# A hybrid encoder layer on eight cores: shorter key copies and paired classes in the dilated mixer, bf16 casts dealt out anew, an early load of U, and the one-hot weights on ScalarE

## The chip, the cores and the metric

One Trainium2 chip, 8 cores (cores 0 to 3 are one die, 4 to 7 the other). Each core computes one of the 8 sequences of the batch with the same program, and no core waits for another. The metric is the device time of the slowest core in microseconds.

## The reference

Per sequence (S = 2048 tokens, D = 1024):

```python
hn = rms_norm(h, g_mix)
c_q, c_kv, k_r, q_d, k_d, v_d = split(hn @ w_in)
o_mla = softmax(q k^T * scale) v                # 8 heads, 96-wide keys, 64-wide values
o_dil = sum over ((128,1), (512,4), (2048,16)) of softmaxed weights * banded_attention   # 8 heads of 64
h = h + concat(rms_norm(o_mla), rms_norm(o_dil)) @ w_out
h = h + peer_ffn(rms_norm(h))                   # 128 x 128 experts, 8 heads, top 16 of each
h = h + sigmoid(rms_norm(h) @ w_gate) * (p @ w_proj)
return rms_norm(h)
# peer_ffn: top-16 of s1 = q1.keys1 and of s2 = q2.keys2, top-16 of the sums, softmax g
#   a = gelu(x . u_tab[expert]);  y = sum over 128 picks of g * a * v_tab[expert]
```

## The kernel before, in words

The kernel never gathers experts. It computes H = gelu(U x) for all 16384 experts, multiplies it by a dense matrix of gates G (zero for experts that a token did not pick) and multiplies by V. G is made from one-hot vectors: a token has 128 picks, each with two indices and a weight, and G of the token is the product of two 128x128 one-hot matrices, one of them scaled by the weights.

Stages, in the order of the program:

- **Projection** (to about 212 us): four blocks of 512 tokens. TensorE makes the columns of `w_in`, ScalarE and VectorE the norms and rotations. Dilated queries and keys lie in `QdT` and `KdT`, two heads in 128 partitions. V goes through DRAM and comes back in two more orders (`V1`, `V2`; the loads of V2 are line L438).
- **Dilated mixer**: 8 heads, 10 units each, listed in `DILS`: two units of pattern "3", four of "2", four of "1". A unit is scores (`dscores`, TensorE), an exponential (ScalarE), a mask (VectorE) and `dpv` (TensorE), which adds into four PSUM banks, one for each block of 512 queries. When a block is complete, `dfin` takes a Ln and an Exp (ScalarE) and a product (VectorE) of 64x512. Keys must stand alone in 128 partitions with the other half zero: a head's keys are copied from `KdT` to `KP[hd % 2]` by a DMA of SP's queue, issued when head hd-2 has made its last scores.
- **Attention (MLA)**: 256 steps of 2 score matmuls, one exponential of 128x1024, 8 weighted matmuls. Beside blocks 1 to 3 stand the "tail" of the block before (norms, `w_out`) and the first part of the routing of block 0.
- **H steps and Y steps**: a list `ORDER` holds what stands where on all engines. Step `h` n is 8 matmuls of 128x512 (L881) with U tile n, and a gelu. Step `y` is 8 matmuls with V (L896). 32 h steps come first (call this the **front**), with the rest of routing 0 and the tail of block 3. Then 480 ticks of one h and one y, with the routing of block b+1 beside the H of block b, and the gated projection (`PLE`) of a finished block.
- **Routing** of a block of 512 tokens: 4 tiles of 128 tokens. For a tile `l1`, `l2`, `lk` are short VectorE operations that find the picks. `tr` transposes them into `T3` (indices and weights by token). 16 steps `oh` then make one-hots for 8 tokens each on VectorE: two compares of 128x1024 and, after the first has written, a product with the weights. Two buffers `OH`. After each `oh` stands `gm` of the step before: 8 matmuls of 128x128 (L868), four evictions of 128x256 by ScalarE (L949, a helper that all activations share) and, each fourth time, a DMA of 1 MB to DRAM (`gm<-s_all`) out of two buffers.
- **Casts**: the float32 tables of U and V become bf16 in DRAM through 128 DMAs of POOL's queue ("casts", 1 MB read and 0.5 MB written each), u and v in turns of 8. Cast c waits for cast c-8. A cast is issued on an event: 6 in the projection, 16 at every fifth dilated unit, 64 at every fourth attention step, 42 at h steps 0, 2, 4, ... The three casts of `w3` to `w16` (4 MB read each, L610) are issued in the dilated mixer. A u tile is needed at h steps 2c and 2c+1.
- The SP queue issues the loads in program order: at `x0`, after the last attention step, `xn` of blocks 0 and 1 and three U tiles. In the front, at the tail's last step, it stores h2 (2 MB) and xn (1 MB) and loads `Y` of blocks 0 and 1 (2 MB each); U tiles n+3 stand behind that.

L1201 is the helper of all VectorE tensor_tensor operations, L406 the one of SP's loads, L573 the one of POOL's.

## Time and profile before

| what | value |
|---|---|
| time, median of 3 runs | 3388.69 us (3382.08 to 3530.63) |
| profiled execution | 3379.25 us; its slowest core's span 3377.7 us |
| other cores of it | 3334.8 to 3377.4 us |
| busy in the span | TensorE 2734.3, VectorE 2022.7, ScalarE 1351.5 us |
| granted TensorE clock | 0.926 of full on the slowest core |

The span is that from the first to the last instruction of the slowest core (core 3), and all rows are of that core. A busy share is an average over stages with different limits, so the table of stretches in the first group is what to start with.

### The profile page before, as it was taken

How to read it: one execution, taken by the hardware profiler on the slowest of the kernel's cores; microseconds unless marked ns; L12 is line 12 of the kernel's file. 1: busy time of each engine (PE TensorE's matmuls, PEld its weight loads, DVE VectorE, ACT ScalarE, POOL GpSimd, SP SyncE). 2: the span in 40 equal slices, each digit the busy share in tenths (PEclk: the TensorE clock that was granted, in tenths of full speed). 3: DMA queues.
4: the chain of work that ended last, by engine and by line, in shares of the span. 5: the costliest groups of instructions: out<-in, count | busy, mean ns of one | idle time of the engine just before them, and what ended most of it. 6: DMA issues, size and time to landing. Idle time of an engine off the chain costs nothing.

```text
span 3377.7 us, 52976 instructions; the slowest of 8 cores (3334.8 to 3377.7 us)
## 1 busy us (share of the span) xinstructions
PE 2734.3 (81%) x16392; PEld 1318.4 (39%) x16392; DVE 2022.7 (60%) x5630; ACT 1351.5 (40%) x2523; POOL 79.5 (2%) x164
## 2 busy tenths in 40 slices
PE   6865777767544687787999998989899898999996
PEld 2335433333222233344444444434444443444442
DVE  5644513878564477788279788538888743232334
ACT  4556886777523223334224334322333432221222
POOL 1000000000000000000000000000000000000000
PEclk9987899989776899999999999999999999999998
DMA  8279597587569789876657777675777767665662
GB/s 178 57 170 120 104 119 175 104 157 157 149 164 156 217 207 206 195 196 176 209 162 205 196 192 191 177 209 175 187 203 191 186 180 209 192 183 184 182 181 69
DMA packets 290607, 580.20 MB, mean 172 GB/s; under 512 B 20448, under 2 KB 158048, under 8 KB 277088
## 3 DMA queue, kind: packets, MB, share of 16 engines
q1 hardware_dynamic: 149728, 426.92, 43.6%
q0 software_dynamic: 8512, 82.78, 18.2%
q10 hardware_dynamic: 132096, 67.11, 8.4%
q8 instruction: 142, 2.33, 0.3%
q14 instruction: 129, 1.06, 0.1%
HBM read 566.19 MB, written 164.63 MB: 216 GB/s over the span
## 4 chain that ended last, share of the span: by engine, by line
PE 48%; DVE 23%; DMA 11%; issue 9%; ACT 6%; SPq 1%; another core or an unknown queue 1%; DVEq 1%; ACTq 0%
PE p_all L881 17%; PE p_all L896 17%; DVE s_all L1201 14%; ACT s_all L949 6%; DMA gm<-s_all 5%; DMA s_all<-u 3%; PE p_all L868 2%; DMA s_all<-s_all 2%; PE p_all L653 2%; DVE s_all L1204 2%; PE p_all L910 2%; PE p_all L792 1%; DVE s_all L1407 1%; PE p_all L842 1%; DVE s_all L1403 1%
## 5 line engine op out<-in xcount | busy, mean ns | idle before, releaser
L949 ACT ACTIVATE s_all<-p_all 128x256 bf16<-128x256 f32 (+5 forms) x2196 | 1150.0, 578 | 1886.8 <-PE p_all L881 1060.0
L1201 DVE TENSOR_TENSOR s_all<-s_all 128x1024 bf16<-128x1024 bf16 (+7 forms) x1692 | 1112.4, 696 | 613.8 <-ACT s_all L949 432.4
L881 PE MATMUL p_all<-s_all 128*128 128x512 bf16 x4096 | 1020.2, 394 | 93.5 <-DMA s_all<-u 93.4
L896 PE MATMUL p_all<-s_all 128*128 128x512 bf16 x4096 | 969.2, 381 | 13.7 <-DVE s_all L1201 13.6
L881 PEld LDWEIGHTS p_all<-s_all 128*128 128x128 bf16 x4096 | 401.2, 101 | 565.9 <-issue 159.3
L896 PEld LDWEIGHTS p_all<-s_all 128*128 128x128 bf16 x4096 | 402.0, 98 | 506.8 <-issue 31.1
L1201 DVE TENSOR_TENSOR s_all<-s_all,p_all 128x512 f32<-128x512 f32 (+1 forms) x320 | 219.5, 686 | 469.5 <-PE p_all L896 403.6
L868 PE MATMUL p_all<-s_all 128*128 128x128 bf16 x2048 | 179.0, 228 | 206.4 <-DVE s_all L1201 138.3
L868 PEld LDWEIGHTS p_all<-s_all 128*128 128x128 bf16 x2048 | 140.3, 101 | 288.0 <-issue 255.6
L949 ACT ACTIVATE s_all<-s_all 128x512 f32<-128x512 f32 (+4 forms) x244 | 142.0, 593 | 126.8 <-DVE s_all L1201 105.9
L792 PE MATMUL p_all<-s_all 128*128 128x512 bf16 x512 | 162.8, 401 | 3.1 <-issue 1.8
L804 PE MATMUL p_all<-s_all 128*128 128x65 bf16 x2048 | 109.9, 198 | 67.4 <-ACT s_all L949 61.6
L804 PEld LDWEIGHTS p_all<-s_all 128*128 128x128 bf16 x2048 | 91.3, 101 | 158.0 <-issue 142.2
L1204 DVE SCALAR_TENSOR_TENSOR s_all<-s_all 128x512 bf16<-128x512 f32 (+2 forms) x164 | 113.7, 746 | 39.3 <-ACT s_all L949 38.1
L1201 DVE TENSOR_TENSOR s_all<-p_all,s_all 128x512 bf16<-128x512 f32 (+2 forms) x136 | 82.1, 625 | 80.9 <-PE p_all L781 53.7
L653 PE MATMUL p_all<-s_all 128*128 128x512 bf16 x448 | 108.7, 393 | 5.4 <-DVE s_all L1204 2.5
L910 PE MATMUL p_all<-s_all 128*128 128x512 bf16 x256 | 62.1, 386 | 18.5 <-DVE s_all L1204 12.0
L653 PEld LDWEIGHTS p_all<-s_all 128*128 128x128 bf16 x448 | 44.9, 101 | 68.3 <-issue 20.0
L828 PE MATMUL p_all<-s_all 128*128 128x512 bf16 x256 | 61.8, 388 | 11.5 <-DVE s_all L1201 5.6
L1407 DVE FIND_INDEX8 s_all<-s_all 128x8 uint32<-128x128 f32 x256 | 68.3, 285 | 0.0
L1409 DVE FIND_INDEX8 s_all<-s_all 128x8 uint32<-128x128 f32 x256 | 68.3, 285 | 0.0
L1403 DVE MATCH_REPLACE8 s_all<-s_all 128x128 f32<-128x128 f32 x256 | 67.7, 276 | 0.0
(102 smaller groups left out, 1202.7 us busy)
## 6 DMA issues: line engine op xcount, KB each, us to landing
s_all<-u SPq DMA_DIRECT2D x512, 256.0 KB, 4.3
s_all<-v SPq DMA_DIRECT2D x256, 512.0 KB, 5.8
gm<-s_all ACTq DMA_DIRECT2D x64, 1024.0 KB, 9.1
s_all<-gm SPq DMA_DIRECT2D x64, 1024.0 KB, 7.3
u<-peer_u POOLq DMA_DIRECT2D x64, 512.0 KB, 9.9
...
```

The costliest lines, as they stand in the source:

```text
L653: ins = h.matmul(pt, lhsT=wt[:, c, :], rhs=hnT[b % 2][:, c, :], start=c == 0, stop=c == 7)
L792: ins = h.matmul(sp[:, 512 * k:512 * k + 512], lhsT=KT[:, hd, 128 * kt:128 * kt + 128], rhs=qb_sb[n // 8 % 2], start=True, stop=True)
L804: ins = h.matmul(acc[:, q, 0:65], lhsT=Pr[n % 3][:, 512 * k + 128 * q:512 * k + 128 * q + 128], rhs=Vaug[:, kt, hd, :], start=kp == 0 and ...
L868: ins = h.matmul(pt[:, q, :], lhsT=o2[:, tp, :, t], rhs=o1[:, tp, :, t], start=True, stop=True)
L881: ins = h.matmul(pt, lhsT=Ub[n % 4][:, c, :], rhs=xn2[b % 2][:, c, :], start=c == 0, stop=c == 7)
L896: ins = h.matmul(pt, lhsT=Vb[k % 4][:, s, :], rhs=Aall[:, (G * 16 + s) % 32, :], start=s == 0, stop=s == 15)
L910: ins = h.matmul(pt, lhsT=wring[n % 4][:, c, :], rhs=xpT[:, c, :], start=c == 0, stop=c == 7)
L949: return h.activation(out=out, in_=in_, func=func, **kw)
L1201: return h.tensor_tensor(out=out, in0=in0, in1=in1, op=op)
L1204: return h.scalar_tensor_tensor(out=out, in0=in0, scalar=gcols[:, g:g + 1], in1=in1, op0=ALU.mult, op1=ALU.mult)
L1403: ins = h.match_replace(out=wk, in_to_replace=v[:, 0:8], in_values=s, imm_value=NEG)
L1407: ins = h.max_index(out=ix[:, 0:8], in_max=v[:, 0:8], in_values=s)
```

## The change

- **Dilated mixer.** VectorE copies the keys (`kcopy`, 64x2048) in place of the DMA: heads 0 and 1 ahead of the first unit, head hd+1 after the third mask of head hd. Pattern "1" is no longer cut by query block but by keys: a unit has 4 score matmuls of up to 256 columns where there were 16 of up to 64, and `dpv` spreads its 4 key tiles over all four banks. `DILS` is ordered so that banks 4 and 5 are done at unit 7 and banks 6 and 7 at unit 9; `dfin` then works on a pair of banks, 64x1024, twice a head where it was four times.
- **Casts.** 8 in the projection, 16 in the mixer, 64 in the attention; the last 40 at h steps 35, 37, 40, 42, ... to 132, none in the front. The casts of `w3` move to attention steps 4, 28 and 52, and the first `w_out` tiles are loaded at step 24.
- **U in the attention.** `x0` stands at attention step 247 and waits only for what its tiles overwrite.
- **One-hots.** One compare of 128x2048 makes both. For block 0 the product with the weights stays on VectorE. For blocks 1 to 3 it is done by ScalarE, 8 activations of 128x128 in place with a per-partition scale (`weight`), at the next `oh` of its order; `gm` then stands two steps behind and `OH` has three buffers.

```diff
-DILS = [("3", 0), ("2", 0), ("1", 0), ("2", 1), ("1", 1), ("3", 1), ("2", 2), ("1", 2), ("2", 3), ("1", 3)]
+DILS = [("3", 0), ("2", 0), ("2", 1), ("3", 1), ("1", 0), ("1", 1), ("1", 2), ("1", 3), ("2", 2), ("2", 3)]
+LAST = {("1", 3): 0, ("2", 3): 1}
...
+        lag = 2 if b else 1
+        if k >= lag:
+            out.append(("gm", i, k - lag))
...
+        if n == 247:
+            out.append(("x0",))
...
-        for hd in range(8):
-            if hd >= 2:
-                e.wait_ge(sig("DS"), 10 * (hd - 2) + 9)
-            hs = slice(64 * (hd % 2), 64 * (hd % 2) + 64)
-            load(f"kp{hd % 2}", hd, KP[hd % 2][hs, :], KdT[hs, hd // 2, :])
...
             elif kind == "x0":
-                e.wait_ge(sig("pv"), 255)
-                e.wait_ge(sig("onorm"), 31)
+                e.wait_ge(sig("S"), 215)
                 load_xn(0)
+                e.wait_ge(sig("qb"), (31,))
                 for n in range(3):
                     load_u(n)
+                e.wait_ge(sig("S"), 231)
                 load_xn(1)
...
         for n in range(256):
+            if n in (4, 28, 52):
+                g = n // 24
+                e.wait_ge(sig("S"), n)
+                load(f"w16{g}", 0, w16_d[8 * g:8 * g + 8], w3_d[8 * g:8 * g + 8])
...
-        for n in range(4 * TICKS):
-            if n % 2 == 0 and casts:
+        for n in range(34, 4 * TICKS):
+            if n % 5 in (0, 2) and casts:
                 e.wait_ge(sig("H"), n)
                 cast(1)
...
+        def weight(b, i, k):
+            o1 = OH[k % 3][:, 0]
+            e.wait_ge(sig("oh"), (b, i, k))
+            for n in range(4):
+                for t in range(2):
+                    x = 8 * k + 2 * n + t
+                    ins = act(o1[:, n, :, t], o1[:, n, :, t], AF.Identity, scale=T3f[:, x:x + 1])
+            sig("ohw").then_inc(ins, (b, i, k))
...
-            c = own.then_inc(tt(o1, io, tok(0), ALU.is_equal))
-            own.then_inc(tt(o2, io, tok(1), ALU.is_equal))
-            e.wait_ge_n(own, c)
-            sig("oh").then_inc(tt(o1, o1, tok(2), ALU.mult), (b, i, k))
+            io = iota2.unsqueeze(1).to_broadcast([128, 8, 128, 2])
+            tok = T3[:, k].rearrange("p x (n t) -> p (x n) t", t=2).unsqueeze(2).to_broadcast([128, 8, 128, 2])
+            c = sig("oh").then_inc(tt(oh.rearrange("p x n i t -> p (x n) i t"), io, tok, ALU.is_equal), (b, i, k))
+            if b == 0:
+                w = T3w[:, 8 * k:8 * k + 8].rearrange("p (n t) -> p n t", t=2).unsqueeze(2).to_broadcast([128, 4, 128, 2])
+                e.wait_ge_n(sig("oh"), c)
+                sig("ohv").then_inc(tt(oh[:, 0], oh[:, 0], w, ALU.mult), (b, i, k))
```

ScalarE in the first dilated head. Rows of 128 partitions are exponentials of a unit, two rows of 64 partitions are the Ln and the Exp of one `dfin`. Before:

```order
L949 ACTIVATE s_all<-p_all 128x1024
L949 ACTIVATE s_all<-p_all 64x512
L949 ACTIVATE s_all<-s_all 64x512
L949 ACTIVATE s_all<-p_all 128x896
L949 ACTIVATE s_all<-p_all 128x992
L949 ACTIVATE s_all<-p_all 64x512
L949 ACTIVATE s_all<-s_all 64x512
L949 ACTIVATE s_all<-p_all 128x896
L949 ACTIVATE s_all<-p_all 128x992
```

The same place after the change:

```order
L955 ACTIVATE s_all<-p_all 128x896 x2
L955 ACTIVATE s_all<-p_all 128x1024
L955 ACTIVATE s_all<-p_all 64x1024
L955 ACTIVATE s_all<-s_all 64x1024
L955 ACTIVATE s_all<-p_all 128x896 x2
L955 ACTIVATE s_all<-p_all 64x1024
L955 ACTIVATE s_all<-s_all 64x1024
L955 ACTIVATE s_all<-p_all 128x1024
```

The Ln and Exp pairs are half as many and twice as wide.

SP's queue from the store of the tail of block 2 to the tail of block 3. `xb` is the load of x for block 3's tail, the three `u16` behind `xn` are the U tiles of `x0`. Before:

```order
L406 DMA xn<-s_all 128x4096
L406 DMA s_all<-xb 128x4096
L406 DMA s_all<-xn 128x4096
L406 DMA s_all<-u16 128x1024 x3
L406 DMA s_all<-xn 128x4096
L406 DMA s_all<-u16 128x1024 x8
```

After:

```order
L411 DMA xn<-s_all 128x4096
L411 DMA s_all<-xn 128x4096
L411 DMA s_all<-u16 128x1024 x3
L411 DMA s_all<-xn 128x4096
L411 DMA s_all<-xb 128x4096
L411 DMA s_all<-u16 128x1024 x8
```

The loads of `x0` now stand ahead of that of x.

ScalarE where the last 16 `oh` steps of block 1's routing stand close together. 128x512 is a gelu, 128x16x16 an eviction of `gm`. Before:

```order
L949 ACTIVATE s_all<-p_all 128x512
L949 ACTIVATE s_all<-p_all 128x16x16 x8
L949 ACTIVATE s_all<-p_all 128x512
L949 ACTIVATE s_all<-p_all 128x16x16 x4
L1133 DMA gm<-s_all 128x16x256
L949 ACTIVATE s_all<-p_all 128x16x16 x4
L949 ACTIVATE s_all<-p_all 128x512
```

After; 128x128 x8 is one `weight`:

```order
L955 ACTIVATE s_all<-p_all 128x512
L955 ACTIVATE s_all<-p_all 128x16x16 x4
L955 ACTIVATE s_all<-s_all 128x128 x8
L955 ACTIVATE s_all<-p_all 128x16x16 x4
L955 ACTIVATE s_all<-s_all 128x128 x8
L955 ACTIVATE s_all<-p_all 128x512
L955 ACTIVATE s_all<-p_all 128x16x16 x4
L955 ACTIVATE s_all<-s_all 128x128 x8
L955 ACTIVATE s_all<-p_all 128x16x16 x4
L1163 DMA gm<-s_all 128x16x256
```

Two weights and two evictions now stand between two gelus, where two evictions stood.

## Rows read from the trace of the kernel before

**Rows 1.** Stretches: us, busy of PE, PEld, DVE, ACT, POOL, clock, DMA share, GB/s.

```profile
233.00:386.00 153.00, 96.54 (x1536) 82.77 (x1536) 73.96 (x111) 113.46 (x144) 9.29 (x19) 0.83 0.84 108
...
411.00:856.00 445.00, 321.85 (x3211) 163.83 (x3211) 251.79 (x870) 330.05 (x464) 31.13 (x64) 0.92 0.81 146
...
975.00:1147.00 172.00, 63.98 (x358) 30.49 (x356) 80.82 (x204) 44.50 (x128) 8.87 (x18) 0.66 0.91 186
...
1170.00:1555.00 385.00, 314.66 (x1686) 148.23 (x1685) 306.59 (x1103) 125.16 (x297) 12.65 (x26) 0.94 0.81 197
1555.00:1610.00 55.00, 42.46 (x284) 22.63 (x283) 44.58 (x72) 26.63 (x80) 0.00 (x0) 0.94 0.70 197
...
1658.00:2232.00 574.00, 525.47 (x2786) 249.83 (x2785) 421.00 (x1269) 201.72 (x456) 0.56 (x1) 0.97 0.69 185
```

**Rows 2.** Groups of instructions by shape, 212 to 400 us: busy, mean ns, idle before.

```profile
L949 ACT ACTIVATE s_all<-s_all 64x512 f32<-64x512 f32 x32 | 20.1, 628 | 2.9
...
L949 ACT ACTIVATE s_all<-p_all 64x512 f32<-64x512 f32 x32 | 18.9, 591 | 1.1 <-PE p_all L741 0.4
...
L949 ACT ACTIVATE s_all<-p_all 128x1024 bf16<-128x1024 f32 x16 | 16.4, 1023 | 46.8 <-PE p_all L700 46.2
...
L700 PE MATMUL p_all<-s_all 128*128 128x128 bf16 x128 | 13.5, 260 | 52.6 <-DMA s_all<-s_all 39.1 <-ACT s_all L949 8.9 <-issue 4.6
```

**Rows 3.** SP's copies of the keys: count, first and last issue, time to landing.

```profile
L406 SPq DMA_DIRECT2D s_all<-s_all x8: 461/462/1768, 221.0 to 347.8; - x8
...
DMA to landing us min/median/max: 10.7/20.8/27.0
```

**Rows 4.** The four loads of V2: first and last issue, time to landing.

```profile
L438 SPq DMA_DIRECT2D s_all<-vd x4: 2683/3062/7559, 204.4 to 213.3; - x4
...
DMA to landing us min/median/max: 18.3/18.7/19.2
```

**Rows 5.** The chain that ended last, front: start, us, what.

```profile
855.51 12.12 DMA s_all<-u
...
975.11 44.80 DMA s_all<-u
```

**Rows 6.** TensorE in order of time, front: start, us, what, idle before.

```profile
1020.04 3.57 PE L881 MATMUL p_all<-s_all 128*128 128x512 bf16 x8 [35.72 <-DMA s_all<-u]
1045.53 3.24 PE L881 MATMUL p_all<-s_all 128*128 128x512 bf16 x8 [21.92 <-DMA s_all<-u]
...
1123.56 1.14 PE L868 MATMUL p_all<-s_all 128*128 128x128 bf16 x8 [11.10 <-ACT s_all L949]
```

**Rows 7.** POOL's queue in order of time, front.

```profile
983.15 0.56 POOL L573 DMA_DIRECT2D s_all<-wpp  x1 [134.97 <-DMA h<-s_all]
...
985.21 3.08 POOL L573 DMA_DIRECT2D v<-peer_v  x6
```

**Rows 8.** Two stretches of 16 h steps, 68 to 84 and 88 to 104 (columns as rows 1).

```profile
1365.00:1452.00 87.00, 67.53 (x377) 32.02 (x375) 68.91 (x245) 30.63 (x76) 3.90 (x8) 0.92 0.94 202
...
1474.00:1549.00 75.00, 64.86 (x365) 31.03 (x363) 69.66 (x250) 28.46 (x72) 0.00 (x0) 0.98 0.64 190
```

**Rows 9.** ScalarE by shape, whole span.

```profile
L949 ACT ACTIVATE s_all<-p_all 128x256 bf16<-128x256 f32 x1024 | 311.7, 391 | 369.3 <-PE p_all L868 330.8 <-DMA gm<-s_all 36.3
...
L949 ACT ACTIVATE s_all<-p_all,s_all 128x512 bf16<-128x512 bf16 x16 | 10.2, 695 | 0.3 <-PE p_all L814 0.3
...
L949 ACT ACTIVATE s_all<-s_all 128x128 f32<-128x128 f32 x16 | 5.0, 313 | 16.7 <-DVE s_all L1201 16.6
```

**Rows 10.** One `oh` and one eviction of `gm`, in order of time.

```profile
2098.28 1.21 ACT L949 ACTIVATE s_all<-p_all 128x256 bf16<-128x256 f32 x4 [1.36 <-PE p_all L868]
2098.52 1.89 DVE L1201 TENSOR_TENSOR s_all<-s_all 128x1024 bf16<-128x1024 bf16 x3 [0.39 <-PE p_all L868]
```

**Rows 11.** By shape, 1680 to 2260 us.

```profile
L868 PE MATMUL p_all<-s_all 128*128 128x128 bf16 x512 | 41.7, 222 | 29.8 <-DVE s_all L1201 25.5 <-ACT s_all L949 4.2
...
L1201 DVE TENSOR_TENSOR s_all<-s_all 128x2048 bf16<-128x2048 bf16 x20 | 24.4, 1222 | 1.6 <-DVE s_all L1201 0.5
```

157 lines of the change are left out of this document (92 added, 65 removed).

## The prediction, made before the changed kernel was run

> **What bounds the kernel now.** I read the table of stretches first, since the shares of the whole span hide four different limits, and then in each stage the wait that ends last. In the dilated mixer (233 to 386 us) TensorE is busy 96.5 of 153 us and ScalarE 113.5 [rows 1], and what TensorE's first matmul of a head waits for is the key copy by DMA, 39.1 us in all [rows 2]. That copy is issued one head ahead and takes a median of 20.8 us to land, up to 27.0 [rows 3], while a head's own work is 14.5 us of ScalarE (worked out below), so the copy sets the pace. The attention (411 to 856 us) is bound by ScalarE, 330 of 445 us [rows 1]. In the front the stretch 975 to 1147 us has TensorE busy 64.0 and VectorE 80.8 of 172 us at a DMA share of 0.91 and a clock of 0.66 [rows 1]: nobody computes, all wait for transfers. The chain of waits names a U load of 44.80 us there and one of 12.12 us right after the attention [rows 5], and TensorE's own rows show idle stretches of 35.72 and 21.92 us for U tiles and one of 11.10 us for ScalarE, which sat behind a store of gates [rows 6]. POOL tells why: it was held 134.97 us by the store of h2 and then let casts go at once, six of v among them [rows 7], up to the eight that may be in flight; they share the DMA engines with the U tiles. In the ticks beside routing 1 (1170 to 1555 us, 73 ticks) VectorE is busy 306.6 of 385 us and DMA 0.81; beside routing 2 TensorE is busy 525.5 of 574 us [rows 1], and what it waits for is the one-hots of VectorE, 25.5 us [rows 11].
>
> **The mixer.** The key copy goes to VectorE. No row shows a 64x2048 copy; the row of a two-source operation of 2048 bf16 columns takes 1.22 us [rows 11], which I take as its upper end, and a quarter of that as the lower. One per head lies beside VectorE's 74 of 153 busy us [rows 1], so it costs nothing as long as ScalarE sets the pace; with VectorE full it would be 8 x 1.22 = 10 us. What is late next is ScalarE. Per head it made ten exponentials of about 0.96 us (1.02 for the full ones) and four pairs of 0.59 + 0.63 us: 14.5 us. Now the pairs are two of about 1.02 + 1.06 (the 1024-wide row [rows 2], plus what the 64x512 from SBUF takes over the one from PSUM): 13.8 us. The score matmuls of pattern "1", 16 of 64 columns to 4 of 256, are not on the path. Eight heads at 14.3 us, which leaves 0.5 us for restarts, and 3 us of tail are 117 us where 153 stood. The start gains little: keys are ready at about 214 us, but the second unit's `dpv` needs V2, whose last load is issued at 213.3 and lands 19.2 us later [rows 4], at 232.5; four exponentials fit before it, 4 us. Sum **-40 us** (ends -25, if the copies also hid a slow restart of TensorE, and -50).
>
> **The attention.** The casts of `w3` move here. They read 12 MB in the first 75 us, where casts already keep the DMA share high (0.81 over the stage [rows 1]). The exponentials wait for no transfer; the `w_out` tiles and the queue behind them may. I take **+8 us** (0 to +20). For block 0 the one-hots are one compare of 1.22 us and, after its write, a product; three operations took 1.89 us [rows 10], so this is +0.1 us each, 2 us in all, inside that number.
>
> **The front.** (1) `x0` is issued before the attention ends, so the 12.12 us for the first U tile go: -12. (2) No cast is in flight. Behind the tail's store TensorE still waits, since 7 MB (h2, xn, two Y) stand ahead of the next U tile in SP's queue. Eight casts that read 8 MB shared the 44.80 us; by bytes 7 of 15 parts would be left, 21 us, and I take 26, so of the idle 35.72 about 17 stay: -18. The 21.92 us go with the casts: -22. (3) A store of gates landed so late that ScalarE and TensorE stood 11.10 us [rows 6]; with half the traffic -8. (4) VectorE's 80.8 us of work in the 172 us [rows 1] stay and do not become the bound: 172 - 48 = 124. One product more per 41 `oh` steps: +2. Sum **-58 us** (ends -35 and -80).
> What the trace shows of the transfers is told; the Trainium skill's DMA: Bandwidth & Descriptors (Queues, rings and completion order) says that each engine takes turns between the queues at the grain of a packet. By that rule a U tile alone on its queue would need half of its 44.80 us, -22 where I have -18; the trace agrees in kind, as the load was slow only beside POOL's burst.
>
> **The ticks beside routing 1.** Two things act against each other. VectorE loses 1.89 - 1.22 = 0.67 us per `oh`, 48 steps in the 73 ticks: 32 us of its 306.6. But casts run through ticks 34 to 134 at 0.4 per tick where 0.5 per tick ran to tick 82. Sixteen ticks took 87 us with casts at a DMA share of 0.94 and 75 us without at 0.64 [rows 8], so a cast costs 12/8 = 1.5 us of tick time. Before, 26 casts stood in these ticks; now 28 of 40. That is +3 us, against up to -32: I take **-20 us** (ends -60 and +25). Another 8 casts fall where ticks ran at TensorE's own pace, at 0.5 to 1 us each, and 4 in the dense ticks: **+8 us**.
>
> **ScalarE's weights.** No row shows a 128x128 activation from and to bf16 with a scale of its own per partition, eight in a row. The row of 128x128 from SBUF takes 313 ns; four of 128x256 take 1.21 us together where one takes 0.391, so they follow each other after 273 ns, and 128 columns less are 105 ns less (from 1023 and 391 ns) [rows 2, 9, 10]. Lower end: 168 ns each. A scale from SBUF adds about 94 ns (695 ns against 601 interpolated for 512 columns [rows 9]); with that and 25 ns for SBUF it is 290 ns, my value; upper end 313 + 94 = 407 ns, no overlap. Per `oh` 2.3 us (1.4 to 3.3). ScalarE has room on average: 201.7 of 574 us plus 64 x 2.3 = 147 is 61% [rows 1]. It has none where sixteen `oh` stand close, two per tick: 2 x (2.3 + 1.21) + 0.6 for the gelu + waits is 8 us per tick, where 9 ticks took 55 us [rows 1]. So routing 1 pays **+10 us** there, routings 2 and 3, with 1.5 per tick, +7 each. Behind each weight stand the evictions and the gelus on ScalarE, and TensorE's next-but-one h step waits for a gelu; two steps of lag for `gm` cover a late weight, not a late gelu.
>
> **The ticks beside routings 2 and 3.** TensorE's waits for one-hots, 25.5 us each [rows 11], and the matmuls at half clock after them (0.97 of full granted there), mostly go, since VectorE gives up 64 x 0.67 = 43 us: -23, and +7 from above: **-16 us each**, -32 in two (ends -80 and +30).
>
> **Sum.** -40 + 8 - 58 - 20 + 8 + 10 - 32 = -124 on the profiled 3379.25 us: 3255. The median of the runs shown is 9 us above the profiled one, and another median would fall between: I say **3260 us**, with 3220 to 3300 as its own range. A measurement of this kernel can tell about 2% (68 us) from no change.
>
> **The rivals.** (A) The forecast, 0.5. (B) The relief is larger: the mixer -48, the front -75, each routing stretch loses all its waits for VectorE (-45, -30, -30), weights at 1.4 us. That is -48 - 75 - 105 + 8 = -220, 3159, and 3164 with the 5 us added above. For it speaks that a stall of TensorE costs twice, by the clock of 0.66 after it [rows 1]; against it the DMA share. 0.15. (C) DMA becomes the bound of the ticks: with all else 10% quicker the cast ticks cannot follow, since 0.94 was already reached [rows 8]. Then the 73 ticks lose 25 instead of gaining 20, and the ticks behind lose 15 instead of 8: +52, 3312. 0.14. (D) Weights at 3.3 us: dense places +25 and twice +17, the relief elsewhere halved: +70, 3330. 0.1. (E) The compare of 2048 columns runs at one column per cycle, 2.2 us, and the change doesn't do what it says on VectorE: +0.3 us per `oh` against now and +1 in block 0, +85 on the forecast, 3345. The row of the same width at 1.22 us speaks against it [rows 11]. 0.06. (F) Slower: ScalarE, which takes its queue in order, sets the pace of all three routing stretches. It waits for a compare, then does the weights, and gelus stand behind. The forecast has a stretch at 574 - 16 = 558 us; to lose the 124 us each must become 599, which is 397 us of ScalarE above the 202 of now, over 64 blocks: from 6.2 us per `oh` the kernel is no faster, and at 7 us a stretch is 650 and the kernel 3379 + 3 x 51 = 3532. That is over twice my price; 0.05.
> The Trainium skill's ScalarE: Activation LUTs (Rules for kernel authors) says that a multiplication belongs on VectorE, not on ScalarE. By its rule the step is a loss, and by prices it is: 2.3 us against 0.67 saved. It is rival F if that time lies on the path; ScalarE's 35% busy in that stretch says that most of it does not.
>
> **How the numbers follow.** A, B and C stand below 3321 us (2% under 3388.69), D and E above it by a little, F far above. Faster by over 2%: 0.5 + 0.15 + 0.12 of C + 0.05 of D + 0.03 = 0.85. Within 2%: 0.11. Slower: 0.04. The range leaves out F, most of E and a part of B and D: **3170 to 3330**.
>
> **What would show it.** In the mixer: first matmuls of a head that wait for VectorE or nobody, and a stage of about 115 us. In the front: no cast between its first and last h step, a first U wait under 3 us, one of 15 to 20 us behind the store of h2, the first y 60 us sooner after the first h. In the ticks: a `weight` of 2.3 us, ScalarE at 60%, waits of L868's matmuls for VectorE nearly gone and for ScalarE instead where the steps are dense; ticks of 5.0 us beside routing 1. It would be wrong if ScalarE's weights hold gelus back in the loose places too, if a cast still costs more than 2 us of tick, or if the mixer finds a new wait in its pairs of banks (unit "3" of the next head needs them back).

## The result, and the profile after

The changed kernel is **1.0% slower**: the ratio of its time to that of the kernel before is 1.0097 (95% interval 1.0069 to 1.0125), with 3414, 3415 and 3422 us against 3382, 3382 and 3389 us for three executions of each. Run again, it gave 1.0107 (1.0069 to 1.0145). The forecast was 3260 us (3255 by its sum, and 5 us for the median). A difference of 1% lies within the 2% that the prediction called "no change", and it gave that outcome 0.11. The first profile of the changed kernel is from an execution in which all eight cores had a lower granted clock (0.825 to 0.861) and took 3450 to 3646 us, so every row and sum of it below is from the second one (slowest core 3405.3 us, all eight between 3382.8 and 3405.3, clock 0.919 to 0.925).

To find where the time went, I took the start of each step (attention step n by its weighted matmuls, dense step n by its h matmuls) from the first weight load of TensorE that belongs to it, on each core, and the median of the eight cores. The mixer ends with the first weight load of the value products behind it. All values are us.

| stretch | before | changed | w3 in mixer | weights on VectorE | both | both, two compares |
|---|---|---|---|---|---|---|
| first scores of the mixer, at | 233.5 | 214.6 | 214.6 | 214.6 | 214.9 | 213.6 |
| first product with V2, at | 238.3 | 227.5 | 227.8 | 227.8 | 227.9 | 226.2 |
| mixer, from its first scores | 154.5 | 136.0 | 144.3 | 136.7 | 145.8 | 144.7 |
| attention, steps 0 to 76 | 95.1 | 99.1 | 97.5 | 100.2 | 96.4 | 95.9 |
| attention, steps 76 to 104 | 68.4 | 133.4 | 71.5 | 130.0 | 69.8 | 69.6 |
| attention, steps 104 to 255 | 275.4 | 278.9 | 280.9 | 278.4 | 277.7 | 280.6 |
| its end to dense step 32 | 312.2 | 265.2 | 261.2 | 265.9 | 267.6 | 264.9 |
| dense 32 to 64 | 161.3 | 160.7 | 161.0 | 161.9 | 162.0 | 160.2 |
| dense 64 to 104 | 218.8 | 199.2 | 207.9 | 204.5 | 205.8 | 206.9 |
| dense 104 to 128 | 109.2 | 133.3 | 133.2 | 117.5 | 116.2 | 116.4 |
| dense 128 to 256 | 574.2 | 600.9 | 601.0 | 594.0 | 593.6 | 589.5 |
| dense 256 to 384 | 580.0 | 593.9 | 595.8 | 587.6 | 585.4 | 580.5 |
| dense 384 to the end | 559.4 | 556.9 | 555.3 | 557.2 | 556.3 | 556.8 |

The first two columns are the result. The mixer ends 37.4 us sooner (388.5 to 351.1): its first scores stand 18.9 us sooner and it is 18.5 us shorter, though it now holds a wait for V2. The front gained 47.0 us. The attention gave back 72.5 (4.0 + 65.0 + 3.5), and the routing stretches 24.1, 26.7 and 13.9.

The stretches of the slowest core of the changed kernel, which answer to [rows 1] (columns as there): the mixer, the attention, steps 16 to 24 of the front, steps 32 to 104, the dense place 104 to 114, and steps 128 to 256.

```profile
230.00:352.00 122.00, 89.00 (x1127) 71.78 (x1126) 73.73 (x101) 106.51 (x112) 7.80 (x16) 0.85 0.41 72
372.00:887.00 515.00, 330.49 (x3211) 166.79 (x3211) 251.93 (x843) 330.79 (x466) 32.62 (x67) 0.86 0.88 139
1002.00:1062.00 60.00, 27.52 (x143) 12.90 (x141) 37.03 (x128) 19.28 (x51) 1.10 (x2) 0.72 0.79 217
1152.00:1521.00 369.00, 310.17 (x1641) 145.84 (x1640) 269.27 (x1002) 220.29 (x648) 13.63 (x28) 0.94 0.85 203
1521.00:1605.00 84.00, 55.65 (x328) 28.21 (x327) 39.51 (x45) 72.67 (x246) 1.94 (x4) 0.86 0.72 186
1655.00:2253.00 598.00, 534.47 (x2788) 252.71 (x2786) 379.71 (x1141) 341.97 (x972) 1.53 (x3) 0.95 0.63 183
```

Read ScalarE's busy time (the fourth pair of numbers) and the DMA share (the last number but one) of each line. In the mixer ScalarE is now busy 106.5 of 122 us, so it sets the pace, and the DMA share fell from 0.84 to **0.41**: the engines that move data are more than half idle there. In the attention ScalarE has the same 330 us as in [rows 1], spread over 515 us instead of 445. In the dense place ScalarE is busy 72.7 of 84 us; [rows 1] has 26.6 of 55.

Where the attention lost its time, the waits between 480 and 607 us say (engine, line, what it waited for: us in total, times, longest):

```profile
DVE s_all L1231 <- PE p_all L834: 74.3, 6, 30.2
ACT s_all L955 <- PE p_all L798: 71.5, 12, 28.7
...
PE p_all L834 <- DMA s_all<-w: 58.1, 3, 26.1
```

VectorE and ScalarE wait for TensorE, and TensorE's `w_out` matmul (L834) waits for a piece of `w`: 58.1 us in three waits. All else in the list follows from that. The rows of the tile `w` tell why: three copies of `w3` by POOL between 379.0 and 433.5 us, and a piece that took 110.5 us from issue to landing (the median of all 96 is 3.2).

```profile
L411 SPq DMA_DIRECT2D s_all<-w x96: 319/320/2071, 406.8 to 3372.2; - x96
L576 POOL DMA_DIRECT2D w<-w x3: 503/503/503, 379.0 to 433.5; - x3
...
  PE p_all L834: 58.1, 3
  PE p_all L848: 13.3, 1
...
DMA to landing us min/median/max: 2.4/3.2/110.5
```

The mixer's groups by shape, 208 to 360 us, answer to [rows 2]:

```profile
L1231 DVE TENSOR_TENSOR s_all<-s_all,p_all 64x1024 bf16<-64x1024 f32 x16 | 19.5, 1219 | 19.8 <-ACT s_all L955 19.8
...
L737 PE MATMUL p_all<-s_all 128*128 128x192 bf16 x64 | 18.3, 286 | 10.5 <-DMA s_all<-vd 8.5 <-DVE s_all L1231 2.0
...
L955 ACT ACTIVATE s_all<-s_all 64x1024 f32<-64x1024 f32 x16 | 16.9, 1054 | 1.5
...
L955 ACT ACTIVATE s_all<-p_all 64x1024 f32<-64x1024 f32 x16 | 16.3, 1021 | 0.4
...
L703 PE MATMUL p_all<-s_all 128*128 128x128 bf16 x128 | 13.8, 267 | 4.6 <-DVE s_all L1329 4.6
```

The first matmuls of a head waited 39.1 us for the DMA in [rows 2]; now 4.6 us for VectorE's copy (L1329), all of it ahead of the first head. A copy takes 0.69 us, inside the forecast's 0.3 to 1.2. The Ln and the Exp of a pair cost 1.02 + 1.05 us, as forecast. V2 is the new late one at the start, 8.5 us. TensorE in order of time (start, us, what, idle before):

```profile
215.83 1.04 PE L703 MATMUL p_all<-s_all 128*128 128x128 bf16 x8 [4.63 <-DVE s_all L1329]
...
229.55 0.91 PE L737 MATMUL p_all<-s_all 128*128 128x192 bf16 x4 [8.47 <-DMA s_all<-vd]
```

Steps 128 to 256 by shape answer to [rows 11]:

```profile
L955 ACT ACTIVATE s_all<-s_all 128x128 bf16<-128x128 bf16 x512 | 158.8, 433 | 23.6 <-DVE s_all L1231 22.0 <-ACT s_all L955 1.6
L1231 DVE TENSOR_TENSOR s_all<-s_all 128x2048 bf16<-128x2048 bf16 x84 | 102.1, 1221 | 7.3 <-PE p_all L874 1.3 <-DVE s_all L1449 0.9 <-DVE s_all L1231 0.9
...
L874 PE MATMUL p_all<-s_all 128*128 128x128 bf16 x512 | 44.8, 228 | 38.6 <-ACT s_all L955 38.3
```

The weights are 512 activations in 158.8 us, so **2.48 us per one-hot** (forecast 2.3). VectorE no longer makes TensorE wait for one-hots (25.5 us in [rows 11]); ScalarE does, for 38.3 us. The wait was replaced, and the new one is longer.

### The profile page after: what moved, and what is told of

The parts are those of the page before. It is cut to its first block, busy times and chain, and to the rows that moved or that the text cites. A ratio compares the mean times of both kernels' runs of the same rounds, so it can differ in the third digit from the quotient of the medians.

```text
span 3646.1 us, 52906 instructions; the slowest of 8 cores (3450.5 to 3646.1 us)
## 1 busy us (share of the span) xinstructions
PE 2996.7 (82%) x15720; PEld 1385.3 (38%) x16008; DVE 1901.2 (52%) x5174; ACT 1775.3 (49%) x4043; POOL 79.8 (2%) x164
## 4 chain that ended last, share of the span: by engine, by line
PE 58%; DVE 14%; ACT 10%; DMA 8%; issue 6%; another core or an unknown queue 2%; SPq 1%; ACTq 1%; DVEq 0%
PE p_all L887 22%; PE p_all L902 22%; ACT s_all L955 10%; DVE s_all L1231 8%; DMA s_all<-u 3%; DMA gm<-s_all 3%; PE p_all L874 2%; PE p_all L916 2%; PE p_all L657 2%; DVE s_all L1234 2%; PE p_all L848 1%; PE p_all L798 1%; PE p_all L834 1%; DVE s_all L1449 1%
## 5 line engine op out<-in xcount | busy, mean ns | idle before, releaser
L1231 DVE TENSOR_TENSOR s_all<-s_all 128x1024 bf16<-128x1024 bf16 (+10 forms) x1244 | 986.9, 811 | 682.7 <-ACT s_all L955 555.0
L887 PE MATMUL p_all<-s_all 128*128 128x512 bf16 x3986 | 1128.4, 431 | 56.3 <-DMA s_all<-u 45.0
L902 PE MATMUL p_all<-s_all 128*128 128x512 bf16 x4001 | 1095.9, 420 | 21.1 <-DVE s_all L1231 13.7
L955 ACT ACTIVATE s_all<-s_all 128x128 bf16<-128x128 bf16 (+3 forms) x1764 | 614.7, 459 | 182.5 <-DVE s_all L1231 154.0
L902 PEld LDWEIGHTS p_all<-s_all 128*128 128x128 bf16 x4096 | 433.1, 106 | 609.2 <-issue 461.0
L887 PEld LDWEIGHTS p_all<-s_all 128*128 128x128 bf16 x4096 | 430.1, 108 | 609.0 <-issue 479.1
L874 PE MATMUL p_all<-s_all 128*128 128x128 bf16 x2048 | 191.6, 235 | 217.4 <-ACT s_all L955 160.8
L874 PEld LDWEIGHTS p_all<-s_all 128*128 128x128 bf16 x2048 | 148.2, 104 | 301.9 <-issue 285.0
L798 PE MATMUL p_all<-s_all 128*128 128x512 bf16 x461 | 150.9, 402 | 7.2 <-issue 3.4
L810 PEld LDWEIGHTS p_all<-s_all 128*128 128x128 bf16 x2048 | 91.7, 101 | 162.1 <-issue 146.6
L1234 DVE SCALAR_TENSOR_TENSOR s_all<-s_all 128x512 bf16<-128x512 f32 (+2 forms) x164 | 113.8, 746 | 38.8 <-ACT s_all L955 37.4
L834 PE MATMUL p_all<-s_all 128*128 128x512 bf16 x248 | 66.7, 416 | 67.0 <-DMA s_all<-w 56.1
L657 PE MATMUL p_all<-s_all 128*128 128x512 bf16 x439 | 108.4, 396 | 6.5 <-DMA s_all<-wfm 3.2
L916 PE MATMUL p_all<-s_all 128*128 128x512 bf16 x254 | 74.4, 445 | 17.1 <-DVE s_all L1234 11.2
L848 PE MATMUL p_all<-s_all 128*128 128x512 bf16 x252 | 62.7, 409 | 15.3 <-DMA s_all<-w 14.0
L657 PEld LDWEIGHTS p_all<-s_all 128*128 128x128 bf16 x448 | 45.0, 101 | 69.1 <-issue 21.0
```

The source lines that it names most:

```text
L657: ins = h.matmul(pt, lhsT=wt[:, c, :], rhs=hnT[b % 2][:, c, :], start=c == 0, stop=c == 7)
L798: ins = h.matmul(sp[:, 512 * k:512 * k + 512], lhsT=KT[:, hd, 128 * kt:128 * kt + 128], rhs=qb_sb[n // 8 % 2], start=True, stop=True)
L810: ins = h.matmul(acc[:, q, 0:65], lhsT=Pr[n % 3][:, 512 * k + 128 * q:512 * k + 128 * q + 128], rhs=Vaug[:, kt, hd, :], start=kp == 0 and ...
L834: ins = h.matmul(pt, lhsT=wring[n % 4][:, c, :], rhs=oT[:, c, :], start=c == 0, stop=c == 7)
L874: ins = h.matmul(pt[:, q, :], lhsT=oh[:, 1, tp, :, t], rhs=oh[:, 0, tp, :, t], start=True, stop=True)
L887: ins = h.matmul(pt, lhsT=Ub[n % 4][:, c, :], rhs=xn2[b % 2][:, c, :], start=c == 0, stop=c == 7)
```

## The experiments

Times are medians of the executions on which the ratios rest, ratios are to the kernel before on the same chip. The first four runs shared a chip, as did each later four. Stretches in us are compared between chips too; from dense step 384 to the end, which no experiment touched, the runs of all four chips have 554.3 to 558.4 us.

**The changed kernel once more.**

> The changed kernel once more, unaltered. Its only profile so far shows one die at a lower granted clock, so this run is for a second look and for the ratio. Every theory expects 3414 to 3422 us, 1.01 times the kernel before, step 0 of the dense loop some 20 to 45 us later than before although the mixer ended about 25 us earlier.

Measured: 3427 us, ratio 1.0107 (1.0069 to 1.0145). Dense step 0 began 25.5 us later than before (890.0 against 864.5), though the mixer ended 37 us earlier, 12 us more than the expectation had.

### Where the attention's 65 us went

```diff
         for n in range(len(DU)):
+            if n in (8, 16, 24):
+                g = n // 8 - 1
+                load(f"w16{g}", 0, w16_d[8 * g:8 * g + 8], w3_d[8 * g:8 * g + 8])
             if n % 5 == 4:
...
         for n in range(256):
-            if n in (4, 28, 52):
```

> The changed kernel with one part undone: the three copies of w3 (16-bit, 2 MB each) are issued in the dilated mixer again (behind units 8, 16 and 24) and the first four pieces of w are loaded ahead of the attention. Theory 1 (the copies of w3, now in the attention, fill the DMA engines, so that the pieces of w land 40 to 117 us after their issue and TensorE waits some 55 us for them): attention 45 to 65 us shorter, the whole 3350 to 3370 us, against 3414 to 3422. Theory 2 (the attention is longer because its whole DMA load, casts of U and V included, is slow, wherever w3 is copied; the U of the first ticks is late anyway): not over 15 us gained, 3400 or more.

Measured: 3357 us, ratio **0.9924** (0.9889 to 0.996): 70 us less, 1.8 points of the ratio, and faster than before the change. Steps 76 to 104 of the attention fell from 133.4 to 71.5 us and the mixer grew by 8.3. The attention, 61.5 us shorter, and the whole came out as theory 1 says. Its stretches, slowest core, mixer and attention:

```profile
227.00:358.00 131.00, 89.51 (x1120) 74.69 (x1120) 72.12 (x98) 104.73 (x108) 9.30 (x19) 0.84 0.97 110
379.00:830.00 451.00, 321.15 (x3165) 162.54 (x3166) 251.04 (x836) 325.19 (x459) 30.65 (x63) 0.91 0.85 142
```

The mixer's DMA share is 0.97 with the copies in it and 0.41 without; 64 us less of attention (451 for 515) were bought with 9 us of mixer. From these shares the price of the copies can be estimated: 0.97 of 131 us less 0.41 of 122 us are 77 us of all DMA engines. And this is how full they were in the attention of the kernel before, steps 0 to 76, 76 to 104 and the rest (columns as in [rows 1]):

```profile
411.00:506.00 95.00, 74.23 (x787) 34.82 (x788) 15.15 (x36) 78.35 (x90) 9.24 (x19) 0.92 1.02 133
506.00:575.00 69.00, 54.19 (x443) 26.67 (x440) 23.19 (x40) 42.09 (x53) 3.89 (x8) 0.95 0.68 159
575.00:850.00 275.00, 191.10 (x1952) 100.78 (x1951) 211.63 (x783) 204.79 (x314) 17.99 (x37) 0.92 0.76 147
```

The share of 0.81 in [rows 1] is an average. Where the copies were put it was **1.02**, full, already. Steps 0 to 104 had about 20 us of the engines to spare (164 us, less 1.02 of 95 and 0.68 of 69), so by this estimate the copies should make them 57 us longer; 69.0 came. Is it the copies themselves, or all the traffic ahead of the pieces?

```diff
         for n in range(len(DU)):
-            if n % 5 == 4:
+            if n % 3 == 2:
                 e.wait_ge(sig("DS"), n)
                 cast(1)
...
-            if n % 4 == 0:
+            if n % 4 == 0 and n >= 40:
```

> The changed kernel with its copies of w3 where it has them (attention steps 4, 28, 52), but eleven casts of U and V moved from attention steps 0 to 36 into the mixer (one in three units there, none in steps 0 to 39), whose DMA engines stood at a share of 0.43. The weights stay on ScalarE. Theory 1 in its wide form (what matters is the sum of the traffic ahead of the pieces, whoever makes it): attention steps 76 to 104 fall from 133 us to 70 to 90, the mixer grows by 0 to 10, the whole 3355 to 3375 us. Rival (the copies of w3 are themselves too late for steps 76 to 104 when they start at step 4): at most 25 us won, 3390 us or more.

Measured: ratio 0.9992 (0.9975 to 1.0008), 3379 us. The edit moves ten casts, not eleven. Steps 76 to 104 took 88.5 us, and the mixer ended 6 us later. So the copies of `w3` stayed in the attention, and 45 of the 65 us still went: it is the **sum** of the traffic. On the slowest core TensorE waited 15.8 us for pieces at L834, where it had waited 58.1. The stretch came out inside what the theory gave, the whole 4 us above it. The other 17 to 20 us are not a wait beside the copies. On core 4 the three had landed by 472.4 us, and the late pieces were issued from 482.4 to 492.3 us and landed from 510.1 to 512.5. What was in flight then were casts of U and V that stood behind the copies in POOL's queue and took up to 36 us to land; with `w3` in the mixer they took 6 to 14, and pieces issued at the same place landed within 3 to 5. That the pile-up costs these 17 to 20 us is read from the traces; no run tests it.

### The weights on ScalarE

```diff
-            elif kind == "oh" and b and k:
-                weight(b, i, k - 1)
...
+            w = T3w[:, 8 * k:8 * k + 8].rearrange("p (n t) -> p n t", t=2).unsqueeze(2).to_broadcast([128, 4, 128, 2])
+            sig("ohv").then_inc(tt(oh[:, 0], oh[:, 0], w, ALU.mult), (b, i, k))
```

> The changed kernel with one part undone: VectorE multiplies the one-hots by the weights in routings 1 to 3 as in block 0, with the one large compare kept, two buffers and a lag of one step. Theory 1 (the 8 pointer activations per one-hot, some 2.5 us, hold up the gelus of the dense steps and the next one-hot): dense steps 128 to 384 get shorter by 30 to 60 us, the whole 3360 to 3390 us. Rival (my forecast: the relief of VectorE is worth more than ScalarE's time): those steps get longer, the whole 3440 to 3460 us.

> Both parts undone at once, w3 copied in the mixer and the weights on VectorE. If both of the first theories hold the two add up: 3300 to 3330 us, below the kernel before. If only the w3 part matters, 3350 to 3370; if the forecast on the weights was right, 3380 to 3410.

Measured: 3381 us, ratio **0.9983** (0.9962 to 1.0004), and with both parts undone 3330 us, ratio **0.9825** (0.9788 to 0.9861). The two nearly add up: the ratio fell by 1.8 points for `w3`, by 1.2 for the weights, by 2.8 for both. Undoing the weights won 15.8 us in steps 104 to 128, 6.9 in 128 to 256 and 6.3 in 256 to 384. The whole is where theory 1 had it, but steps 128 to 384 won 13 us and not 30 to 60, so the theory's "hold up the gelus" is not true of every step. In finer steps (changed kernel against both undone):

| dense steps | before | changed | both undone |
|---|---|---|---|
| 144 to 224, loose | 333.1 | 327.9 | 337.8 |
| 224 to 240, dense place | 79.9 | 98.6 | 81.8 |
| 104 to 120, dense place | 81.6 | 105.6 | 85.8 |

In the loose steps ScalarE's weights **win** 10 us against VectorE's with the one large compare (5.6 against VectorE's with two compares, 333.5, see below). In the dense places they lose 17 to 20. This is ScalarE in one of those, in order of time, changed kernel (start, us, what, idle before):

```profile
1543.21 0.60 ACT L955 ACTIVATE s_all<-p_all 128x512 bf16<-128x512 f32 x1 [2.74 <-PE p_all L887]
1543.71 2.47 ACT L955 ACTIVATE s_all<-s_all 128x128 bf16<-128x128 bf16 x8
1547.47 2.48 ACT L955 ACTIVATE s_all<-s_all 128x128 bf16<-128x128 bf16 x8 [1.29 <-DVE s_all L1231]
1549.82 1.65 ACT L955 ACTIVATE s_all<-p_all 128x512 bf16<-128x512 f32 x5
```

A gelu of 0.60, two sets of weights of 2.47, evictions of the gates: they fill ScalarE, and the next gelu stands behind them. Steps 104 to 112 take 7.6 us each (60.9 in all). So the weights were dealt out, ScalarE's where the steps are loose (the first three quarters of the tokens of a routing), VectorE's in the dense place:

```diff
+def wact(b, i):
+    return b > 0 and i < 3
...
-        lag = 2 if b else 1
+        lag = 2 if wact(b, i) else 1
```

> The changed kernel with w3 copied in the mixer, and the weights dealt out: on ScalarE for the first three quarters of the tokens of routings 1 to 3, which fall between ordinary dense steps, on VectorE for the last quarter, whose 16 one-hots stand close together in two groups of 8 steps at the end of a routing. Theory 1 refined (ScalarE has room between the ordinary steps, and the loss of the weights lies in the dense place alone, 20 us in each block): the dense places stay as with VectorE, the steps ahead of them as with ScalarE, 5 to 15 us below the version with all weights on VectorE, 3308 to 3328 us. Rival (the weights on ScalarE cost time wherever they are, and the better steps ahead of the dense place were the casts'): 3330 us or more.

Measured: 3322 us, ratio 0.9794 (0.9766 to 0.9822), 0.3 points below both undone; the intervals overlap. Steps 128 to 256 took 587.7 us (593.6), 256 to 384 took 578.7 (585.4). The dense place 224 to 240 took 84.4 (81.8), the loose 144 to 224 took 328.4 (337.8). In routing 1's dense place a loss is left: steps 104 to 128 took 121.4 (116.2). The gain of the median core is clear, that of the whole time less so.

### One large compare

```diff
-            c = sig("oh").then_inc(tt(oh.rearrange("p x n i t -> p (x n) i t"), io, tok, ALU.is_equal), (b, i, k))
+            c = own.then_inc(tt(oh[:, 0], io, tok(0), ALU.is_equal))
+            sig("oh").then_inc(tt(oh[:, 1], io, tok(1), ALU.is_equal), (b, i, k))
```

> The version with both parts undone, and two compares of 1024 columns for a pair of one-hots in place of the one of 2048. Theory (three operations took 1.89 us, a 2048-column compare takes 1.22 us and a product of 1024 columns 0.63: the merge saves 0.04 us of VectorE for each one-hot): within 4 us of the 3323 to 3333 us. Rival (the one large compare holds VectorE longer in a row and delays the products that the dense steps wait for): 5 to 15 us shorter, above all in steps 144 to 224 and 272 to 352, which are 6 to 7 us longer than in the kernel before.

Measured: **3309 us, ratio 0.9765** (0.9725 to 0.9804), the lowest ratio of all runs, against 3330 and 0.9825 with one compare, on another chip; the intervals overlap a little. The size is the rival's, and a version with one compare on the same chip (the late first loads, below) shows the same difference in the loose steps (337.3 against 333.5, 337.6 against 332.5). By stretches: 4.1 us less in loose steps 144 to 224 and 4.5 in 272 to 352, 4.1 and 4.9 in the whole stretches, 1.8 in 32 to 64, so 12 us on the median core. VectorE in order of time on one core, first with one compare, then with two (each line an entire group; x2 is compare and product):

```profile
1707.60 2.01 DVE L1218 TENSOR_TENSOR s_all<-s_all 128x2048 bf16<-128x2048 bf16 x2
```

```profile
1703.33 1.89 DVE L1218 TENSOR_TENSOR s_all<-s_all 128x1024 bf16<-128x1024 bf16 x3
```

A one-hot pair with its product takes 2.01 us with the merged compare and 1.89 with two. The starts (medians on core 4, 1700 to 2600 us) show the parts. In the changed kernel 2048 columns followed by an independent operation are worth 1135 ns from start to start, and with two compares twice 1024 are 1204, so the merge saves 69 ns. But the product needs the compare's result, and in the version with one compare it starts 1324 ns after it, 189 ns later than an independent operation would. With two compares the product follows the second one and needs only the first. So the rival's direction held, but the reason is this wait, not that VectorE is held longer in a row. The Trainium skill, Perfetto Trace Analysis (Optimizing Scalar/DVE Operations), gives each VectorE operation on SBUF an overhead of some 60 ns and says that grouping can raise the throughput if the engine is saturated. The rows agree with the 60 ns (69); the gain is gone here, where the next operation depends on the grouped one.

Put together with the dealt-out weights (one compare where ScalarE multiplies, two where VectorE does):

> The hybrid version (w3 in the mixer, weights on ScalarE for three quarters of the tokens of routings 1 to 3), with two compares of 1024 columns wherever VectorE multiplies behind them, and the one of 2048 where ScalarE does. Theory 4 (a product right behind the one large compare waits for its end, 2.01 us for the three against 1.89, so the merge costs 0.12 us for each of these one-hots; without a product behind it, it saves 0.07): 5 to 12 us below the hybrid, ratio to the kernel before 0.974 to 0.978, some 3295 to 3312 us. Rival (the 18 us between the versions with one and with two compares were the chip's, since they ran on different ones): no difference to the hybrid, 0.979 to 0.983.

Measured: 3308 us, ratio 0.9781 (0.9759 to 0.9803). The median core went from 3306 to 3294 us, and steps 0 to 32, where block 0's products are, from 259.7 to 255.8. The ratio fell only from 0.9794, which is inside both intervals, so the whole time alone cannot choose between theory 4 and its rival. Nor can it be told from the version with two compares and all weights on VectorE.

### The front and the casts of U and V

```diff
-        for n in range(34, 4 * TICKS):
-            if n % 5 in (0, 2) and casts:
+        for n in range(4 * TICKS):
+            if n % 2 == 0 and casts:
```

> The version with both parts undone (w3 copied in the mixer, weights on VectorE), and now also the casts of U and V in the dense steps as before the change: one at every second step from step 0, instead of two in five from step 34. Theory 3 (the late casts are still under way at step 132, their traffic makes the pieces of w late for the pq products and costs 12 us there; early casts slow the loads of U in steps 16 to 24): steps 128 to 136 fall from 56 to 44 us, 120 to 128 by 3 to 5, steps 64 to 80 rise by 15 to 23, steps 0 to 32 rise by 10 to 35, the whole 3335 to 3365 us against 3323 to 3333. Rival (the early first loads of U and of the normed block alone won the 38 us of steps 16 to 24, the casts play no part there): steps 0 to 32 stay within 10 us, the whole 3315 to 3335 us.

Measured: 3371 us, ratio 0.9945 (0.9927 to 0.9963), 41 us above its base. Dense steps by stretches, casts as before against casts from step 34: 16 to 24 took 95.5 against 55.7; 64 to 80 took 103.2 against 80.9; 120 to 136 took 71.2 against 87.6. The kernel before has 93.1, 100.9 and 71.2. Theory 3 held in kind; steps 0 to 32 rose by 44 us, more than its 35, and the whole stands 6 us above its range. So the late casts alone gave the front nearly all its gain (44 of 47 us), the sparser ones gave steps 64 to 80 theirs, and the price is at 120 to 136. In the changed kernel TensorE has two waits for U left in the front. The second, behind the store of h2, is the one that [rows 6] showed with 35.72 us:

```profile
893.61 3.57 PE L887 MATMUL p_all<-s_all 128*128 128x512 bf16 x8 [7.99 <-DMA s_all<-u]
...
1034.78 5.70 PE L887 MATMUL p_all<-s_all 128*128 128x512 bf16 x16 [21.96 <-DMA s_all<-u]
```

The last casts go out at 1681 us, step 134. TensorE on another core at step 132, where the pq products of the next routing need pieces of `w`:

```profile
1672.05 8.71 PE L848 MATMUL p_all<-s_all 128*128 128x512 bf16 x32 [8.02 <-DMA s_all<-w]
```

Three runs looked for a better place, the first from the version with both parts undone, the others from the hybrid ones.

```diff
# e_casts_dealt: 20 casts in the mixer, every second step from 34, third w3 copy at step 114
-            if n % 5 in (0, 2) and casts:
+            if n % 2 == 0 and casts:
# e_casts_gap: one cast at each of steps 24 to 33
-        for n in range(34, 4 * TICKS):
-            if n % 5 in (0, 2) and casts:
+        for n in range(24, 4 * TICKS):
+            if (n < 34 or n % 5 in (0, 2)) and casts:
# e_hybrid_casts_24, from the hybrid with two compares: from 24, two in five
-        for n in range(34, 4 * TICKS):
+        for n in range(24, 4 * TICKS):
```

> The version with both parts undone, and the casts dealt otherwise: 20 instead of 16 in the mixer, at every second dense step from 34, and the third copy of w3, which only the last stages need, at step 114 instead of in the mixer. Theory 3 (casts under way at step 132 cost 12 us): steps 128 to 136 fall from 56 to 44 to 47 us, the mixer gains 0 to 8, steps 34 to 104 lose at most 8: the whole 3305 to 3325 us. Rival (the wait at step 132 is the four-deep ring of pieces, not the casts' traffic): steps 128 to 136 stay at 56, the whole 3323 to 3340 us.

Measured: 3361 us, ratio 0.9917 (0.99 to 0.9935). Steps 128 to 136 fell to 43.6 as theory 3 says and its rival, the ring, does not; but the mixer grew by 4 us where it was to gain, steps 64 to 80 rose from 80.9 to 101.5 and 112 to 120 (the `w3` copy) from 34.9 to 47.0, and the whole missed both ranges. Four casts in ten steps pass there, five in ten do not.

> The hybrid version (w3 copied in the mixer, weights on ScalarE for three quarters of the tokens), and ten of the casts of U and V moved into dense steps 24 to 33, one at each; the rest at two in five steps as before. Steps 24 to 32 take 12 us each and the load of the DMA engines is low there. Theory 3 (what costs is a cast that shares the DMA engines with loads that a step waits for: up to step 24 and at 132): steps 24 to 32 stay at 96 us, 128 to 136 fall from 57 to 44 us, 120 to 128 from 33 to 28, steps 64 to 88 get 0 to 20 shorter, the whole 3285 to 3305 us. Rival (casts in steps 24 to 34 hold up the gate stores and loads there as much): steps 24 to 34 get 10 us longer or more, the whole 3305 to 3325 us.

> The same, and the third copy of w3, which the last stages alone need, at dense step 24 instead of in the mixer, the casts one at each step from 25 to 33. Theory (the mixer with all three copies is 8 us longer than with none, its DMA engines being full): mixer 3 us shorter, steps 24 to 34 not longer, the whole 2 to 5 us below its neighbour. Rival (a copy of w3 and nine casts in 100 us are more than the engines carry): steps 24 to 40 5 to 20 us longer, the whole above its neighbour by so much.

Measured: 3334 us, 0.9843 (0.9773 to 0.9913), and 3338 us, 0.9842 (0.9784 to 0.9899). Steps 24 to 32 took 117.7 and 126.8 us against 96.0, as both rivals say; 128 to 136 fell to 43.6 in both, and the wholes are above the ranges given. The mixer with two copies (164.5 us to the first attention step) is no shorter than with three (164.8). The DMA share of 0.61 in steps 24 to 32 of the hybrid was no room. The trace with ten casts there shows why (ScalarE, slowest core, in order of time):

```profile
1031.38 18.33 ACTq L1165 DMA_DIRECT2D gm<-s_all  x1
1049.81 0.60 ACT L957 ACTIVATE s_all<-p_all 128x512 bf16<-128x512 f32 x1 [18.51 <-issue]
1054.62 1.21 ACT L957 ACTIVATE s_all<-p_all 128x256 bf16<-128x256 f32 x4 [4.22 <-DMA gm<-s_all]
```

ScalarE itself issues the stores of gates and stands 18.3 us at one issue and 4.2 us for a buffer. Two stores took 29.9 and 27.4 us to land, where the hybrid's slowest core has 10.4 and 8.0.

> The same, and the casts of the dense steps from step 24 on instead of 34, still two in five, so that the last falls near step 110 to 124 instead of 134. Ten casts, one at each of steps 24 to 33, had cost 22 us in steps 24 to 32 and won 19 in 120 to 136. Theory (four casts there load the engines less): steps 24 to 32 cost 3 to 10 us, 120 to 136 win 17 to 19, the whole 5 to 15 us below its neighbour. Rival (any cast in steps 24 to 32 delays the gate stores as much): the whole equal to its neighbour or above it.

Measured: 3308 us, ratio 0.9777 (0.9751 to 0.9803), equal to its neighbour, as the rival has it. Steps 24 to 32 cost 7.7 us, 128 to 136 won 11.9, and the median core is 10 us shorter, but the slowest core is not (3306.7 against 3306.2 us).

```diff
-        if n == 247:
-            out.append(("x0",))
...
+    out.append(("x0",))
```

> The version with both parts undone (w3 in the mixer, weights on VectorE), and the first loads of the normed block and of U behind the end of the attention again. Theory (the early loads take away the wait between attention and dense step 0, 14 us before the change and 7 to 8 with it): 5 to 12 us longer from the end of the attention to step 0, the rest alike, the whole 3328 to 3345 us. Rival (the early loads win nothing, since steps 0 to 8 wait for the next loads instead): the whole within 4 us of 3323 to 3333.

Measured: 3333 us, ratio 0.9838 (0.9782 to 0.9895), against 0.9825: nothing that can be told. From the attention's end to step 0 it takes 14.4 us instead of 8.2, but to step 32 it is 271.8 against 267.6: the early loads are worth 4 us, not 12.

### The keys of the mixer

```diff
-        kcopy(0)
-        kcopy(1)
...
+            load(f"kp{hd % 2}", hd, KP[hd % 2][hs, :], KdT[hs, hd // 2, :])
```

> The version with both parts undone, and the keys of the dilated mixer copied by the SP queue's DMA again instead of by VectorE; the classes stay in pairs. Theory (the copies by DMA came late, 40 us of idle ahead of the first products of a head before the change, so the keys are most of the mixer's gain): mixer 15 to 30 us longer, the whole 3340 to 3360 us. Rival (the paired classes and their fewer instructions are the gain, the mixer being bound by ScalarE's exponentials): mixer not over 8 us longer, 3323 to 3340 us.

Measured: 3351 us, ratio 0.9889 (0.9867 to 0.9911). The mixer ended 20.3 us later (381.4 against 361.1): its first scores came at 230.8 instead of 214.9, and from there it took 151.4 us against 145.8. The wait is back (by shape, mixer, this run):

```profile
L710 PE MATMUL p_all<-s_all 128*128 128x128 bf16 x128 | 13.9, 268 | 39.0 <-DMA s_all<-s_all 38.3 <-issue 0.7
```

The DMA's copies thus cost most at the start, where the first one makes TensorE wait until 231 us and hides the later wait for V2. Of the 27.4 us by which the mixer ends sooner with `w3` in it (388.5 to 361.1), 20.3 are the keys. The other 7.1 are the pairs of classes and whatever else differs ahead of them (the casts in the projection); no run takes these apart. The theory held.

**The copies of w3 in the attention, swapped, on the hybrid.**

> The hybrid version with two compares and the traffic of the first run of this call: copies of w3 in the attention, eleven casts more in the mixer in their place. If the wide form of theory 1 holds, the mixer is shorter by 0 to 8 us than with w3 in it and the attention longer by 0 to 15: 3295 to 3325 us. If the copies of w3 are too late at steps 4 to 52 in any case, 3330 us or more.

Measured: 3332 us, ratio 0.9846 (0.982 to 0.9872) from two executions, worse than the copies in the mixer (0.9781), and where the second branch has it, not the wide form of theory 1. On cores 4 to 7 steps 76 to 104 took 89.8 us against 69.4, the 20 us that were left in the swapped run above, and the mixer ended 3.7 us sooner.

## Why the prediction was wrong, point by point

The sign was wrong: -124 us were forecast, +30 came (median core span 3368.3 to 3398.6). The steps, by the table above:

- **The attention, +8 forecast, +72.5 measured. This is the step that failed most.** I wrote that the exponentials wait for no transfer and that "the `w_out` tiles and the queue behind them may", and then capped that at +20 without working it out. I took the average share of 0.81 [rows 1] for steps 0 to 76, where the share was 1.02, and never set the 12 MB against it: some 77 us of all DMA engines, where about 20 were free. Nor did I ask what TensorE does when a piece is late: it works in order and stops altogether, scores included (58.1 us in three waits), so ScalarE, the bound of the stage, stops too (71.5 us). The swapped run shows that 45 of the 65 us in steps 76 to 104 are the sum of the traffic.
- **Routings 2 and 3, -16 each forecast, +26.7 and +13.9 measured.** The price of the weights was right (2.3 us forecast, 2.48 measured), and nearly so were 8 us per dense step (7.6). Wrong was where they count. The 25.5 us of TensorE's wait for one-hots [rows 11] did go, but ScalarE made it wait 38.3 us. I charged 7 us for the dense place since the average there was "1.5 per tick"; it cost 18.7 us in steps 224 to 240. And the loose steps had little to give: 333.1 us before against 327.9, VectorE's relief of 0.67 us per one-hot being worth 5 us of the 23 I booked. To this come 12.6 us in steps 128 to 136 (43.6 in every run whose casts are over by then), for casts that I had charged to steps of TensorE's own pace at +8, but not to the loads of `w` and U there.
- **The dense place of routing 1, +10 forecast.** Steps 104 to 128 lost 24.1. The same cause: my own 8 us per tick against the 55 us that nine ticks took would have been +17, and I booked +10; and the place is 16 steps long.
- **The ticks beside routing 1, -20 forecast, -19.6 measured** in steps 64 to 104, and nothing in 32 to 64. The number is right for another reason. I derived it from VectorE's relief; the runs give it to the sparser casts (steps 64 to 80: 100.9 before, 77.9 changed, 103.2 with the old casts). The relief is not clear there: with the weights back on VectorE steps 64 to 104 took 5.3 us more in one pair of runs and 2.1 less in the other. The 1.5 us per cast were too low near full load: 8 casts instead of 6 or 7 in these 16 steps cost over 20 us. A cast of more than 2 us was one of the signs that I had named for being wrong.
- **The mixer, -40 forecast, -37.4 measured** at its end. Mechanism and next bound as forecast, the wait for V2 too (8.5 us; its first product came at 227.5 us, where I had it at 232.5). From there to the end it took 123.6 us, where I had 117 for the whole stage. Of the gain 8 us exist only as long as `w3` is elsewhere, which I did not count.
- **The front, -58 forecast, -47.0 measured.** The wait of 35.72 us fell to 21.96 where I had 17, and the one of 21.92 is gone, for the reason given. The early loads, booked at -12, are worth 4: the first U tile still makes TensorE wait 7.99 us, where I had under 3.
- **One compare:** booked at +0.1 us per one-hot in block 0, which is what the traces show (0.12). With the weights on ScalarE it saves 0.07, not the 0.67 that I attributed to merge and weights together; nearly all of that was the product that moved.

The rivals: F has the right mechanism, ScalarE's order, but it needed 6.2 us per one-hot over whole stretches; it acts at 2.48 us where the one-hots are dense. No rival had the attention. The gains came nearly as large as forecast (37.4 + 47.0 + 19.6 = 104 of 118 us); the sign was lost by the terms that I had priced too low or not at all.

Still open: why the slowest core does not follow the median (the spans of one run's cores differ by 17 to 54 us in the faster versions). A version with `w3` in the attention and a piece ring deeper than four was not tried, nor one with the copies spread over steps 104 to 255, where the share was 0.76.
